# A decoder block on eight cores: the start-up sums, the fc1 releases and the second tile's mixer are scheduled anew

**Profiler page.** The page is one execution under the profiler, slowest core; times in us unless marked ns, Lnnn a source line. Parts: engine busy times, 40 slices in busy tenths (PEclk is TensorE's granted clock), DMA queues, the critical chain, the costliest instruction groups (busy, mean ns, idle before and its releaser), DMA issues.

```text
span 1371.9 us, 26775 instructions; the slowest of 8 cores (1361.6 to 1371.9 us)
## 1 busy us (share of the span) xinstructions
PE 1285.6 (94%) x8734; PEld 858.4 (63%) x8878; DVE 713.0 (52%) x1910; ACT 514.2 (37%) x1123; POOL 358.1 (26%) x360
## 2 busy tenths in 40 slices
PE   4793589999999999999999999999999999999996
PEld 1361355766667676767666676767676666767674
DVE  1257434556465565646464655556464647465421
ACT  0121222525353443434353535334343525353321
POOL 1000223434333233222222221232222322222231
PEclk9885678999999999999999999999999999999998
DMA  9998997999778575535354354435353543534352
GB/s 221 298 287 206 214 167 118 171 168 166 172 154 193 158 188 154 158 121 170 123 145 148 124 156 136 149 116 174 107 165 123 157 136 125 168 124 124 124 172 105
DMA packets 89755, 219.03 MB, mean 160 GB/s; under 512 B 5906, under 2 KB 6162, under 8 KB 85780
## 3 DMA queue, kind: packets, MB, share of 16 engines
q1 hardware_dynamic: 72180, 174.16, 39.6%
q0 software_dynamic: 17440, 43.16, 20.7%
HBM read 235.29 MB, written 25.17 MB: 190 GB/s over the span
## 4 chain that ended last, share of the span: by engine, by line
PE 89%; DMA 6%; DVE 2%; issue 2%; SPq 0%; DVEq 0%; ACT 0%; POOL 0%; ACTq 0%; POOLq 0%
PE ps L587 32%; PE ps L465 31%; PE ps L445 8%; PE ps L419 4%; PE ps L425 4%; PE ps L409 4%; DMA fc2buf<-w_fc 4%; DMA fc_sb<-wada 3%; PE ps L394 2%; PE ps L487 1%; PE ps L481 1%; DVE fc_sb L902 1%; PE ps L433 1%; PE ps L510 0%; PE ps L498 0%
## 5 line engine op out<-in xcount | busy, mean ns | idle before, releaser
L587 PE MATMUL ps<-hP,fc_sb 128*128 128x256 bf16 x4096 | 489.4, 275 | 4.2 <-ACT hP L612 4.2
L465 PE MATMUL ps<-fc2buf,hid 128*128 128x512 bf16 x1936 | 470.8, 383 | 21.1 <-DMA fc2buf<-w_fc 15.2
L368 POOL TENSOR_TENSOR hid<-rl 128x512 bf16<-128x512 f32 x256 | 273.7, 1069 | 780.2 <-ACT rl L702 774.7
L587 PEld LDWEIGHTS ps<-hP,fc_sb 128*128 128x128 bf16 x4096 | 402.2, 99 | 91.4 <-issue 6.6
L465 PEld LDWEIGHTS ps<-fc2buf,hid 128*128 128x128 bf16 x2048 | 200.7, 98 | 209.6 <-issue 26.5
L702 ACT ACTIVATE rl<-ps 128x512 f32<-128x512 f32 x256 | 153.3, 599 | 370.1 <-PE ps L587 368.7
L445 PE MATMUL ps<-w_out_sb,yT 128*128 128x512 bf16 x496 | 119.3, 390 | 8.4 <-DVE tmp L854 7.4
L612 ACT ACTIVATE hP<-ps,mc 128x128 bf16<-128x128 bf16 x256 | 92.9, 467 | 60.2 <-PE ps L394 50.7
L445 PEld LDWEIGHTS ps<-w_out_sb,yT 128*128 128x128 bf16 x512 | 51.0, 100 | 71.9 <-issue 18.0
L667 ACT ACTIVATE junk<-ps 128x512 bf16<-128x512 f32 x64 | 38.2, 597 | 147.3 <-PE ps L445 147.3
L751 DVE TENSOR_SCALAR hP<-ps,mc 128x128 bf16<-128x128 bf16 x256 | 67.5, 336 | 43.1 <-PE ps L394 42.0
(11 more groups left out here) (94 smaller groups left out, 1003.0 us busy)
## 6 DMA issues: line engine op xcount, KB each, us to landing
fc2buf<-fc2s SPq DMA_DIRECT2D x200, 512.0 KB, 3.8
fc2buf<-w_fc POOLq DMA_DIRECT2D x56, 512.0 KB, 8.7
xb<-x SPq DMA_DIRECT2D x16, 1024.0 KB, 7.6
out<-xb SPq DMA_DIRECT2D x32, 512.0 KB, 6.0
fc_sb<-wada SPq DMA_DIRECT2D x12, 1024.0 KB, 36.9
fc_sb<-wadb SPq DMA_DIRECT2D x10, 1024.0 KB, 26.0
fc_sb<-w_fc POOLq DMA_DIRECT2D x4, 2048.0 KB, 31.1
fc2s<-fc2buf SPq DMA_DIRECT2D x16, 512.0 KB, 6.9
```

Source lines behind the costliest of these rows:

```text
L368: e.tensor_tensor(out=hid[:, jp % 3, :], in0=rl[:, jp % 2, :], in1=rl[:, jp % 2, :], op=ALU.mult).then_inc(S["g_hid"], 1)
L465: ins = e.matmul(ps[:, 2 * s + hf, :], lhsT=hid[:, jp % 3, jj * T + s * 128:jj * T + (s + 1) * 128], rhs=fc2buf[:, sl, jj, hf * 512:(hf + ...
L587: ins = e.matmul(ps[:, FB[jp % 2], jj * T:(jj + 1) * T], lhsT=fc1_sb[:, fc1_home(jp // 4), k, (j % 8) * 128:(j % 8 + 1) * 128], rhs=h2T[:, ...
```

**Old kernel.**

| quantity | value |
|---|---|
| median of 3 runs | 1370.82 us (1369.88 to 1371.85) |
| profiled execution, its own time | 1373.77 us |
| span of its slowest core in the trace | 1371.9 us |
| spans of the eight cores | 1361.6 to 1371.9 us |
| TensorE busy | 1285.6 us (94%) |
| VectorE busy | 713.0 us (52%) |
| ScalarE busy | 514.2 us (37%) |
| GpSimd busy | 358.1 us (26%) |
| chain that ended last: TensorE, DMA | 89%, 6% |

**Computes.**

```python
def reference(x, c, ...):                 # x (8, 4096, 1024), c (8, 1024)
    mod = silu(c) @ w_ada + b_ada         # six vectors of 1024 per sequence
    shift1, scale1, gate1, shift2, scale2, gate2 = split(mod, 6)
    h = rms_norm(x, norm1_pre) * (1 + scale1) + shift1
    z = h @ w_in                          # 1024 -> 512 (u), 512 (v), 512 (pooling)
    y_a = spatial_gating(z[..., :1024])   # gelu, layer norm of v, causal 128x128 mix, times u
    y_b = multiscale_pool(z[..., 1024:])  # trailing mean minus token, projection
    mix = concatenate([y_a, y_b]) @ w_out
    x = x + gate1 * rms_norm(mix, norm1_post)
    h = rms_norm(x, norm2_pre) * (1 + scale2) + shift2
    f = square(relu(h @ w_fc1)) @ w_fc2   # 1024 -> 4096 -> 1024
    return x + gate2 * rms_norm(f, norm2_post)
```

**Patch.** There are four parts. The sums of v = 0 and 1 are accumulated along their rows (into `unit(v, k)`) and not into the first row, so the rows already read come free one after another; the loads of gate2's rows and of the fc1 quarters wait on other counts accordingly. TensorE's reduction of the scale2 sum moves between the two halves of the first tile's output projection. The second tile's first norm moves ahead of the FFN, and its mixer stages are spread over steps 0 to 7 of the first FFN by the table `FIRST` and not over steps 3 to 11. On VectorE the second sum is no longer split by the next norm. The other tiles keep their stage numbers.

```diff
@@ -28,6 +28,13 @@
 CH_COL = {0: 0, 1: 8, 3: 16, 4: 24}
 MB = (6, 7)
 FB = (4, 5)
+
+STEADY = {3: 3, 4: 4, 5: 5, 6: 6, 8: 8, 10: 10, 11: 11, 13: 13, 14: 14, 15: 15}
+FIRST = {0: 4, 1: 5, 2: 6, 4: 8, 6: 10, 7: 11, 13: 13, 14: 14, 15: 15}
+
+
+def stage(i, jp):
+    return (FIRST if i == 0 else STEADY).get(jp, 0)
 
 
 class Count:
@@ -268,8 +275,10 @@
             slot = PAIR_HOME[v][j]
             if v < 2:
                 e.wait_ge(S["p_ada"], slot + 1 + (8 if v == 1 else 0))
-            elif slot < 8:
-                e.wait_ge(S["d_unit"], 8 + 2 * slot + 2)
+            elif slot == 2:
+                e.wait_ge(S["d_unit"], 15)
+            elif slot == 3:
+                e.wait_ge(S["p_red"], 2)
             e.dma_start(out=home8(slot), in_=wadb_v[:, v, j, :]).then_inc(S["l_wa%d" % slot], 16)
 
         def sync_program(e):
@@ -327,7 +336,10 @@
 
         def pool_fc1(e, c):
 
-            e.wait_ge(S["p_red"], 1 if c < 2 else c)
+            if c % 2 == 0:
+                e.wait_ge(S["d_unit"], 5 if c == 0 else 13)
+            else:
+                e.wait_ge(S["p_red"], c)
             e.dma_start(out=fc1_sb[:, fc1_home(c), :, :].rearrange("p k n -> p (k n)"),
                         in_=fc1_v[:, c, :]).then_inc(S["l_fc1_%d" % c], 16)
 
@@ -376,7 +388,7 @@
                     if n == 3:
                         pool_fc1(e, 3)
                     if i + 1 < NT:
-                        pool_mix(e, i + 1, jp)
+                        pool_mix(e, i + 1, stage(i, jp))
                 pool_slab(e, 16 * i + 18)
                 pool_slab(e, 16 * i + 19)
 
@@ -502,7 +514,7 @@
         def pe_late(e, v):
 
             e.wait_ge(S["d_unit"], 8 * v + 8)
-            acc = unit(v, 0 if v < 2 else 7)
+            acc = unit(v, 7)
             if v < 2:
                 e.wait_ge(S["d_mc"], 1)
                 col0 = CH_COL[LATE[v]]
@@ -511,8 +523,7 @@
                                    start=True, stop=True)
             else:
 
-                e.wait_ge(S["a_t2"], 1)
-                e.wait_ge(S["d_t2"], 1)
+                e.wait_ge(S["a_vg"], 4)
                 for hf in range(2):
                     ins = e.matmul(ps[:, MB[hf], :], lhsT=ones[:, :], rhs=acc[:, hf * 512:(hf + 1) * 512],
                                    start=True, stop=True)
@@ -562,8 +573,8 @@
             pe_ada(e, 11)
             e.wait_ge(S["l_wout"], 16)
             pe_mix(e, 0, 10)
+            pe_late(e, 0)
             pe_mix(e, 0, 11)
-            pe_late(e, 0)
             pe_mix(e, 0, 15)
             pe_late(e, 1)
             for i in range(NT):
@@ -594,7 +605,7 @@
                     if n == 4:
                         e.wait_ge(S["d_gp"], 6)
                     if i + 1 < NT:
-                        pe_mix(e, i + 1, jp)
+                        pe_mix(e, i + 1, stage(i, jp))
                 pe_fc2(e, i, 14)
                 pe_fc2(e, i, 15)
 
@@ -673,7 +684,7 @@
                         e.wait_ge(S["a_sq2"], 2 * i + 1)
                     elif i + 1 < NT:
 
-                        e.wait_ge(S["a_sq1"], 2 * i + (4 if i > 0 else 2))
+                        e.wait_ge(S["a_sq1"], 2 * i + 4)
                     e.activation(out=junk[:, 0:2, :].rearrange("p a c -> p (a c)"), in_=xs(slot, s), func=AF.Square,
                                  accum_out=sm[:, c_ss2 + s:c_ss2 + s + 1]).then_inc(S["a_sq2"], 1)
             elif m == 14:
@@ -685,14 +696,23 @@
             e.wait_ge(S["l_cv"], 16)
             e.activation(out=sm[:, c_th:c_th + 8], in_=cv[:, C_C:C_C + 8], func=AF.Tanh, scale=0.5).then_inc(S["a_th"], 1)
             e.wait_ge(S["g_init"], 2)
-            for m in range(1, 16):
-                if m == 4:
-                    e.wait_ge(S["d_wm"], 1)
-                    e.activation(out=wsp_sb[:].rearrange("p h t -> p (h t)"), in_=vg[:, 0, :],
-                                 func=AF.Identity).then_inc(S["a_wsp"], 1)
-                if m in (4, 15):
-                    e.wait_ge(S["d_mc"], 2 if m == 4 else 4)
-                act_mix(e, 0, m)
+            act_mix(e, 0, 1)
+            act_mix(e, 0, 3)
+            e.wait_ge(S["d_wm"], 1)
+            e.activation(out=wsp_sb[:].rearrange("p h t -> p (h t)"), in_=vg[:, 0, :],
+                         func=AF.Identity).then_inc(S["a_wsp"], 1)
+            e.wait_ge(S["d_mc"], 2)
+            act_mix(e, 0, 4)
+            act_mix(e, 0, 5)
+            act_mix(e, 0, 6)
+            act_mix(e, 0, 10)
+            act_mix(e, 0, 11)
+            act_mix(e, 1, 1)
+            act_mix(e, 0, 13)
+            act_mix(e, 0, 14)
+            e.wait_ge(S["d_mc"], 4)
+            act_mix(e, 0, 15)
+            act_mix(e, 1, 3)
             for i in range(NT):
                 for jp in range(16):
                     n = 16 * i + jp
@@ -700,8 +720,8 @@
                     if n >= 2:
                         e.wait_ge(S["g_hid"], n - 1)
                     e.activation(out=rl[:, jp % 2, :], in_=ps[:, FB[jp % 2], :], func=AF.Relu).then_inc(S["a_relu"], 1)
-                    if i + 1 < NT and (jp > 1 or i == 0):
-                        act_mix(e, i + 1, jp)
+                    if i + 1 < NT:
+                        act_mix(e, i + 1, stage(i, jp))
                     if jp == 12 and i + 2 < NT:
                         act_mix(e, i + 2, 1)
                 e.wait_ge(S["p_fc2"], 16 * i + 16)
@@ -899,8 +919,8 @@
                 e.wait_ge(S["d_unit"], 8 * v + k)
                 if v == 2 and k == 1:
                     e.wait_ge(S["d_gb"], 1)
-                e.scalar_tensor_tensor(out=unit(v, 0 if v < 2 else k), in0=unit(v, k), scalar=scv[:, k:k + 1],
-                                       in1=unit(v, 0 if v < 2 else k - 1), op0=ALU.mult, op1=ALU.add).then_inc(S["d_unit"], 1)
+                e.scalar_tensor_tensor(out=unit(v, k), in0=unit(v, k), scalar=scv[:, k:k + 1],
+                                       in1=unit(v, k - 1), op0=ALU.mult, op1=ALU.add).then_inc(S["d_unit"], 1)
 
         def dve_gate2_bias(e):
 
@@ -983,20 +1003,21 @@
             e.wait_ge(S["d_gp"], 4)
             dve_mix(e, step, 0, 10)
             dve_mix(e, step, 0, 11)
-            dve_late(e, 1, range(4))
+            dve_mix(e, step, 1, 1)
             dve_mix(e, step, 0, 13)
             dve_mix(e, step, 0, 14)
-            dve_late(e, 1, range(4, 8))
+            dve_late(e, 1, range(8))
             dve_modulation(e, 1)
             e.wait_ge(S["d_mc"], 4)
             dve_mix(e, step, 0, 15)
+            dve_mix(e, step, 1, 3)
             dve_late(e, 2, range(1))
             dve_gate2_bias(e)
             dve_late(e, 2, range(1, 4))
             for i in range(NT):
                 for jp in range(16):
-                    if i + 1 < NT and (jp > 1 or i == 0):
-                        dve_mix(e, step, i + 1, jp)
+                    if i + 1 < NT:
+                        dve_mix(e, step, i + 1, stage(i, jp))
                     if i == 0 and jp == 1:
                         dve_late(e, 2, range(4, 8))
                     if i == 0 and jp == 3:
```

**After the run.** Change in run time: +0.71%.

The changed kernel took 1380.86 us (median of 6 runs, 1378.94 to 1381.68) beside 1370.76 us for the kernel before: ratio 1.0071, 95% interval 1.0058 to 1.0084. It is slower, where 8 us of gain were forecast. Some executions of either kernel fall into a slower state at a lower granted clock; the ratios here leave them out. The span of the profiled execution's slowest core is 1379.7 us (core 1).

The account below looks back on a forecast made before the run. Bounds: a serial VectorE chain before the first FFN, late weights within it. 13.3 us of waits, minus 5 us later start, minus 2 us new wait, plus about 2 us clock: 8 us gained, 1362.5 us, range 1352 to 1372.

Parts of the forecast that it names:

- I estimate that the FFN starts 5 us later: Before the first tile's FFN: the moved reduction and the sums behind a root delay its start, a cost of 5 us.
- the reduction amid the projection: On TensorE, the first sum's reduction now precedes the second half of the output projection: about 2.8 us late.
- the sums behind a root: On VectorE, four sums that filled a wait now run behind a reciprocal root of the next tile: about 2.4 us.
- The idle stretch of the DMA engines: Before the FFN, engines nearly idle from about 117 to 122 us; releasing fc1 near 107 us fills the gap.
- The gain inside the first FFN: In the first tile's FFN, TensorE's waits for the first and fifth fc2 slabs, 13.3 us, go away.
- a new wait of 2 us: Slabs are issued later, so a wait of 1 to 3 us on VectorE or a slab stays, counted as 2 us.
- The clock term: In the first FFN, TensorE's clock reaches full speed sooner than about 230 us, a gain of about 2 us.
- The strongest way to the other side: VectorE's longer queue starts the FFN 8 us late and stalls TensorE anew: 1375 us; chance of slower 0.11.

**Why the prediction was wrong.**

**The main cause.** The second tile's x came late on the cores that set the time, and ScalarE stood waiting for it in front of the first tile's second norm. Releasing the first fc1 quarter after five sums (at 103.44 us instead of 120.72 us on the slowest core) put a cast load of 2 MB beside the rows and the x still in the other queue; the second quarter followed at 111.39 us. That queue's rate fell from 336 to 84 GB/s, and x took 45.7 us where it had taken 12.7 us (18.7 and 19.5 us on the two cores of before with the same granted clock, 1.00). The change had also put the second tile's first norm ahead of the first tile's second norm, so ScalarE waited 25.50 us for x, the second sum on VectorE stood behind the same wait, and the FFN began at 168.80 us instead of 144.60 us (136.41 and 137.77 us at the same clock).

With the one release put back to the first reduction, and all else as changed, x took 12.8 to 17.4 us on the eight cores, the wait was gone on all of them, and the kernel took 1365.88 us beside 1374.23 us for the kernel before (ratio 0.9939, 0.9922 to 0.9955). With the release left early and the load of x moved to the front of its queue it took 1365.23 us; with both left and only the norm put behind, 1370.62 us. The early release alone, in the schedule of before, left x as late (43.4 us), hardly delayed the FFN (137.22 us on that core), and took about 1369.3 us. It takes both parts to lose.

**The two queues shared the engines unevenly.** The load of x was issued at 96.52 us and the first fc1 load at 103.44 us, and still they shared: from 104 to 138 us the cast loads took 74.0% of the engines' time and the queue of x 26.2%. The Trainium skill, "DMA: Bandwidth & Descriptors", section "Queues, rings and completion order", states that each DMA engine goes round the queues it has work for, a packet at a time. The trace agrees in that an earlier issue protects nothing across queues.

**The step that failed** was "I estimate that the FFN starts 5 us later". It counted the reduction amid the projection (2.8 us) and the sums behind a root (2.4 us), and took the landing of x for granted, since before it came 12.7 us after its issue and was first wanted at 150 us. The term for the wait on x was missing; it measured 25.50 us. What was counted was sized well: with the release put back, the FFN began at 149.35 us, 4.75 us later than before, on a core with nearly the same clock (0.86 from 60 to 100 us, before 0.87).

**The idle stretch of the DMA engines** was read rightly, and it was filled. But the prediction read filling it as free, while up to about 113 us the other queue was still delivering x. The gap began only after that. With the release put back, fc1 went out at 109.77 to 114.84 us, about when x landed, and the wait for x did not arise.

**The gain inside the first FFN** came in about the size forecast, but not from the early release. With the release put back, from its start to the second tile's FFN took 92.9 us instead of 107.0 us: 14.1 us, where 13.3 us less a new wait of 2 us plus 2 us of clock had been forecast. TensorE's waits for fc2 slabs in this stretch, 14.7 us before, were gone on that core. The prediction had the first slabs no longer queue behind fc1 because fc1 goes out after five sums. Yet here it did not, and the waits went; with the early release alone they stayed for the most part, 8.5 to 20.3 us on the eight cores against 9.1 to 20.5 us before. So most of the gain came from the rest of the change: the second tile's mixer in the first steps, and the reduction moved forward, which lets even the fc1 load that waits for it go out at 114.84 us instead of 120.72 us. How much each of these gave is not shown. The clock term was not there: from 220 to 230 us the granted clock was 0.81 on that core, as before.

**The strongest way to the other side**, a longer queue on VectorE that starts the FFN 8 us late, named another mechanism: VectorE sat idle 23.4 us itself, behind ScalarE's square sum of x. And the gain that it had return to waits stayed: the first FFN with the mixer took 90.13 us (103.07 and 105.98 us on the cores of before with the same clock).

**The loss falls on the cores with the higher clock.** On cores granted 1.00 from 60 to 100 us the sums begin some 4 us sooner, and fc1 goes out 4 us sooner too, while x is no further in its queue: in the kernel before it landed at 113.1 us on a core at 1.00 and on one at 0.87. When the changed kernel was run again beside the kernel before, the cores with the higher clock (0.966 or more over the whole run) ended at 1370.3 to 1375.2 us instead of 1357.8 to 1363.7 us, the others (0.961 or less) at 1361.4 to 1370.1 us instead of 1365.8 to 1372.1 us; on average 12 us were lost on the ones and 6 us gained on the others. The prediction was worked out on the slowest core of before, at 0.87, and for such cores its 8 us of gain was not far off. It did not ask what the change does to the faster cores, and these now set the time. How many cores are fast matters little: executions with all eight at the higher clock took 1376.27 to 1377.0 us there, those with four 1375.04 to 1376.53 us. Why the ratio was 1.0071 at first and 1.0025 then is open, and so is why a core gets the one clock or the other.

**What to carry to other kernels.**

Before a large load is released earlier, list what is still on its way in the other queues and who waits for it next in program order: an idle gap of the DMA engines begins only where the last of these has landed. An instruction put ahead of others on an in-order engine makes its input a condition for all of them; load that input first, or keep the instruction behind. And read all cores, before the change too: a race won on the cores of one clock can be lost on those of the other, and the cores that set the time after a change need not be those that set it before.

**What the runs showed of the hardware that was not expected.**

- A cast load beside a plain one did not share evenly: 74.0% of the DMA engines' time against 26.2% over 34 us, and the plain queue fell to a quarter of its rate (336 to 84 GB/s).
- A release 4.56 us earlier went with another load landing some 18 us later: in one execution of the changed kernel, on a core that issued fc1 at 107.34 us x landed at 120.7 us, 20.3 us after its issue; on one that issued it at 102.78 us x landed at 138.5 us, 42.6 us after its own.
- Cores that run the same program were granted different clocks, 0.86 or 1.00 from 60 to 100 us, in one and the same execution, and the faster start made the later end.
